# Modulation rows loaded once in two halves, token sums in four banks, lows and squares moved between engines

### What does this kernel compute?

```
FFN_DIM = 2816
def modulate(h, shift, scale):
    return h * (1 + scale) + shift
def swiglu(h, w_gate, w_up, w_down):
    return (jax.nn.silu(h @ w_gate) * (h @ w_up)) @ w_down
```

### Which lines change?

- A unit is now half a row (128 x 512). The first halves of all 40 rows are loaded in the up stage, the second halves in the down stage, into four buffers. A unit is multiplied for the context (`cond_half(h, 1)`) and then for the latent stream (`cond_half(h, 0)`); `add_halves` adds the two halves. In the third network all units of the up stage are multiplied for both streams, those of the down stage for the context only in the first 8 rows. Half the conditioning is loaded and passed through silu in each stage.
- The token sums of the two parts lie in four PSUM banks instead of two and are made interleaved, before the first `classic` product is finished.
- The low parts of the activations are made by POOL for 8 tiles and by DVE for 14 (before 4 and 18).
- In networks 0 to 2 the squares are taken by ACT into PSUM, and DVE adds them (before, DVE squared and added).

```diff
-ACT_BY_POOL = 4
-LAT_ROWS = 40
-CTX_ROWS = (40, 40, 8)
-CTX_AT = ((3, 6, 6, 6, 7, 7, 5), (8, 5, 6, 6, 6, 6, 3), (4, 4, 0, 0, 0, 0, 0))
+LOW_BY_POOL = (0, 1, 2, 4, 7, 10, 13, 16)
+LOW_BY_DVE = tuple(f for f in range(FT) if f not in LOW_BY_POOL)
+EARLY_LOWS = 2
+FFN_ROWS = 40
+UNIT_ROWS = 2 * FFN_ROWS
+ADA_BUFFERS = 4
+DOWN_UNITS = ((4, 6, 6, 6, 6, 6, 6), (8, 6, 6, 6, 6, 5, 3), (4, 6, 6, 6, 6, 6, 6))
+CTX_FROM_LAST = 8
...
+        def t_place(part, i):
+            return ps[:, 4 + 2 * part + (i in (2, 3)), :]
+
+        def cond_half(h, q):
+            return ps[:, 4 + 2 * h + q, :]
+
+        def cond_halves(h):
+            return ps[:, 4 + 2 * h:6 + 2 * h, :]
...
-            def ada2_row(f, k, op, buffers):
-                e.wait_ge(ada2_done, op + 1)
-                e.dma_start(buffers[op % 2][:, :], ada_d[bass.ds(ADA_H + LAT_ROWS * f + k, 1)].rearrange("a p n -> p (a n)"))\
-                    .then_inc(ada2_landed[op % 2], 16)
+            def unit(f, u, b, buffers):
+                h = u // FFN_ROWS if isinstance(u, int) else 0
+                e.wait_ge(ada2_done, UNIT_ROWS * f + u + 1)
+                e.dma_start(buffers[b][:, :], ada_d[bass.ds(ADA_H + FFN_ROWS * f + u - FFN_ROWS * h, 1), :,
+                                                    2 * T * h:2 * T * h + 2 * T].rearrange("a p n -> p (a n)"))\
+                    .then_inc(ada2_landed[b], 16)
...
                 e.wait_ge(chunk_done, 1 + m0 - (0 if f else OUT))
-                e.dma_start(ada_up[0][:, :], cond_d[:, 0, :]).then_inc(cond_in, 16)
+                e.dma_start(cond_first[:, :, :], cond_d[:, :, 0:2 * T]).then_inc(cond_in, 16)
+                for q in range(2):
+                    unit(f, q, q, ada_up)
                 load(m1, RING, W8, wu_d, row0 + 2 * CLASSIC)
                 e.wait_ge(norm_split, 4 + H_SPLITS + 2 * KT * (f + 1))
-                e.wait_ge(c_silu, 2 * LAYERS + 2 * f + 1)
                 for q in range(2):
-                    ada2_row(f, q, op0 + q, ada_up)
+                    unit(f, 2 + q, 2 + q, ada_up)
                     for q in range(2):
-                        k = 2 * (n - 1) + q
-                        ada2_row(f, k, op0 + k, ada_up) if isinstance(n, int) else ada2_pair_row(k, q)
...
+                e.wait_ge(ada2_done, ADA_BUFFERS + UNIT_ROWS * f + FFN_ROWS)
+                e.dma_start(cond_second[:, :, :], cond_d[:, :, 2 * T:4 * T]).then_inc(cond_in, 16)
                 e.wait_ge(chunk_done, 1 + d0)
-                e.dma_start(ada_down[0][:, :], cond_d[:, 1, :]).then_inc(cond_in, 16)
+                for u in range(ADA_BUFFERS):
+                    unit(f, FFN_ROWS + u, u, ada_down)
-                k = 0
+                u = FFN_ROWS + ADA_BUFFERS
                 for o in range(KT - 1):
-                    for _ in range(CTX_AT[f][o]):
-                        ada2_row(f, k, op0 + LAT_ROWS + k, ada_down)
-                        k += 1
-                    if o + 2 < KT:
-                        for j in range(RING):
+                    for j in range(RING):
+                        for _ in range((j + 1) * DOWN_UNITS[f][o] // RING - j * DOWN_UNITS[f][o] // RING):
+                            if u < UNIT_ROWS:
+                                unit(f, u, u % ADA_BUFFERS, ada_down)
+                                u += 1
+                        if o + 2 < KT:
                             e.wait_ge(lo_done, d0 + RING * (o + 2) + j + 1)
                             down_load(o + 2, j)
...
                 def turn_b12(part):
-                    if part:
-                        e.wait_ge(t_split, 8 * f + 4)
-                    e.activation(both(ps[:, 4, :], 2), plain_h[:, 2 * part:2 * part + 2, T:2 * T], ACT.Copy)\
+                    e.activation(both(ps[:, 4 + 2 * part, :], 2), plain_h[:, 2 * part:2 * part + 2, T:2 * T], ACT.Copy)\
                         .then_inc(b_turned, 1)
 
-                def t_highs(part, names):
-                    for i in names:
-                        e.wait_ge(t_summed, 8 * f + 4 * part + (3, 1, 2, 4).index(i) + 1)
-                        e.activation(th[i][:, 2 * part:2 * part + 2, :], both(ps[:, 5 if i in (3, 2) else 4, :], 2), ACT.Copy)\
+                def t_highs(first, last):
+                    for k in range(first, last):
+                        part, i = T_ORDER[k]
+                        e.wait_ge(t_summed, 8 * f + k + 1)
+                        e.activation(th[i][:, 2 * part:2 * part + 2, :], both(t_place(part, i), 2), ACT.Copy)\
                             .then_inc(t_high, 1)
-                t_highs(0, (3, 1, 2, 4))
+                turn_b12(1)
+                t_highs(0, 4)
                 e.wait_ge(chunk_done, 1 + m0 + 1)
                 a11(0, 0)
                 a12(0, 0)
+                t_highs(4, 8)
                 classic(0)
+                e.wait_ge(t_split, 8 * f + 8)
                 sum_high(0, 0, 2)
                 sum_high(0, 0, 3)
-                turn_b12(1)
-                t_highs(1, (3, 1, 2, 4))
+                e.wait_ge(cond_in, 16 * LAYERS + 32 * f + 16)
+                e.activation(cond_halves(0), cond_first[:, :, :], ACT.Silu).then_inc(c_silu, 1)
                 e.wait_ge(chunk_done, 1 + m0 + 3)
                 sum_high(0, 0, 1)
                 sum_high(0, 0, 4)
                 classic(1)
                 a22(0, 0)
-                e.wait_ge(cond_in, 16 * LAYERS + 32 * f + 16)
-                e.wait_ge(t_split, 8 * f + 8)
-                e.activation(cond_bank(0), ada_up[0][:, :], ACT.Silu).then_inc(c_silu, 1)
+                e.wait_ge(c_silu, 2 * LAYERS + 2 * f + 1)
...
                 e.wait_ge(cond_in, 16 * LAYERS + 32 * f + 32)
-                e.activation(cond_bank(0), ada_down[0][:, :], ACT.Silu).then_inc(c_silu, 1)
+                e.wait_ge(lo_sum, 5 * NS * (f + 1))
+                e.activation(cond_halves(1), cond_second[:, :, :], ACT.Silu).then_inc(c_silu, 1)
+                def square(o):
+                    e.wait_ge(emptied_d, 4 + d0 + RING * o + RING)
+                    if not (isinstance(o, int) and o == 0):
+                        e.wait_ge(squares_added, (KT - 1) * f + o)
+                    e.activation(both(ps[:, 3, :], 2), xk(o, 2), ACT.Square).then_inc(tile_squared, 1)
...
                 before_high, behind_high, rest = steps
-                e.wait_ge(mod_ready, (9, 14, 19)[f])
                 for j in range(RING):
                     c = j + AHEAD
+                    if j == 1:
+                        square(KT - 2)
+                        e.wait_ge(mod_ready, (9, 14, 19)[f])
                     before_high(j)
...
-                for t in range(ACT_BY_POOL):
-                    e.wait_ge(tile_high, FT * f + t + 1)
-                    e.tensor_tensor(al[:, t, :], act[:, t, :], ah[:, act_high_at(t), :].bitcast(F32), ALU.subtract)\
-                        .then_inc(tile_low_p, 1)
+                def tile_lows(*tiles):
+                    for t in tiles:
+                        e.wait_ge(tile_high, FT * f + t + 1)
+                        e.tensor_tensor(al[:, t, :], act[:, t, :], ah[:, act_high_at(t), :].bitcast(F32), ALU.subtract)\
+                            .then_inc(tile_low_p, 1)
+
+                tile_lows(0, 1, 2)
                 e.sem_inc(lo_done, 2 * NS)
-                for c in range(AHEAD):
-                    split(d0 + c, c, WD[c])
+                split(d0, 0, WD[0])
+                tile_lows(4)
+                split(d0 + 1, 1, WD[1])
+                tile_lows(7, 10)
+                split(d0 + 2, 2, WD[2])
+                tile_lows(13, 16)
...
-            def modulate2(op, parity, lap, k, q, buffers):
-
-                row = buffers[parity][:, :]
-                e.wait_ge(ada2_landed[parity], 16 * lap + 16)
-                e.scalar_tensor_tensor(out=row, in0=row, scalar=1.0, in1=cond_bank(0), op0=ALU.mult, op1=ALU.mult,
-                                       accum_out=mod[:, bass.ds(ADA_H + k, 1), q]).then_inc(ada2_done, 1)
+            def unit(f, u, b, lap, h, k, buffers, context=True):
+
+                steps = UNIT_ROWS * f + u if context else None
+                row = buffers[b][:, :]
+                first = halves_of_mod[:, bass.ds(k, 1), :] if h == 0 else mod[:, bass.ds(ADA_H + FFN_ROWS * f + k, 1), :]
+                e.wait_ge(ada2_landed[b], 16 * lap + 16)
+                if context:
+                    e.scalar_tensor_tensor(out=ada_scratch[:, :], in0=row, scalar=1.0, in1=cond_half(h, 1), op0=ALU.mult,
+                                           op1=ALU.mult, accum_out=first[:, 0, 1:2]).then_inc(ada2_step, 1)
+                    e.wait_ge(ada2_step, steps + 1)
+                e.scalar_tensor_tensor(out=row, in0=row, scalar=1.0, in1=cond_half(h, 0), op0=ALU.mult, op1=ALU.mult,
+                                       accum_out=first[:, 0, 0:1]).then_inc(ada2_done, 1)
+
+            def add_halves(f, k0, k1):
+                here = mod[:, ADA_H + FFN_ROWS * f + k0:ADA_H + FFN_ROWS * f + k1, :]
```

(175 more changed lines are left out.)

5 lines of the change are left out of this document (removed).

### Where does the old version spend its time?

The page is one execution under the profiler, slowest core; times in us unless marked ns, Lnnn a source line. Parts: engine busy times, 40 slices in busy tenths (PEclk is TensorE's granted clock), DMA queues, the critical chain, the costliest instruction groups (busy, mean ns, idle before and its releaser), DMA issues.

```text
span 2280.8 us, 45932 instructions
## 1 busy us (share of the span) xinstructions
PE 2161.9 (95%) x15636; PEld 2022.8 (89%) x15644; DVE 1315.6 (58%) x2574; ACT 1248.6 (55%) x2280; POOL 1459.8 (64%) x891
## 2 busy tenths in 40 slices
PE   8999999999799998699999988799999999999999
PEld 8999999999799976678999867699988988999999
DVE  6643476535677776677777756677773621233313
ACT  5455554555788831235888611688852423565444
POOL 6865888579588743323777533377864554548997
PEclk9999999999999999799999999899999999999999
DMA  8943488434366556511556466266644432325555
GB/s 294 280 149 108 155 285 269 153 112 160 121 222 220 200 184 233 210 60 56 211 206 219 162 243 242 81 231 220 221 171 131 155 112 93 102 93 176 185 183 158
DMA packets 125094, 402.78 MB, mean 177 GB/s; under 512 B 14632, under 2 KB 23336, under 8 KB 124592
## 3 DMA queue, kind: packets, MB, share of 16 engines
q1 hardware_dynamic: 124976, 401.21, 51.6%
HBM read 393.54 MB, written 1.05 MB: 173 GB/s over the span
## 4 chain that ended last, share of the span: by engine, by line
PE 70%; DVE 11%; DMA 8%; issue 4%; ACT 4%; POOL 4%; SPq 0%; DVEq 0%; POOLq 0%; ACTq 0%
PE ps L2838 8%; PE ps L2840 8%; PE ps L2839 8%; PE ps L2540 8%; PE ps L2541 8%; PE ps L2542 8%; DMA ada_down<-in_ada_dram 6%; POOL w_low L1443 3%; DVE ada_down L1694 3%; PE ps L2933 2%; PE ps L2934 2%; PE ps L2935 2%; DVE act_low L2169 2%; PE ps L2589 1%; PE ps L2590 1%
## 5 line engine op out<-in xcount | busy, mean ns | idle before, releaser
L1443 POOL TENSOR_TENSOR w_low<-raw,w_high 128x1024 fp32r<-128x1024 f32 (+3 forms) x422 | 929.8, 2220 | 591.4 <-ACT w_high L749 587.2
L749 ACT ACTIVATE w_high<-raw 128x1024 fp32r<-128x1024 f32 (+3 forms) x415 | 401.1, 971 | 628.6 <-DMA raw<-in_wd_dram 187.3
L2540 PE MATMUL ps<-h_high,w_high 128*128 128x256 f32 (+2 forms) x1448 | 427.7, 295 | 3.3 <-POOL w_low L1443 2.6
L2541 PE MATMUL ps<-h_low,w_high 128*128 128x256 f32 (+2 forms) x1448 | 418.2, 289 | 0.0
L2542 PE MATMUL ps<-h_high,w_low 128*128 128x256 f32 (+2 forms) x1448 | 418.1, 289 | 0.0
L2838 PE MATMUL ps<-t_high,w_high 128*128 128x256 f32 x960 | 269.9, 281 | 20.7 <-ACT hn L1087 20.4
L2933 PE MATMUL ps<-act_high,w_high 128*128 128x512 f32 (+1 forms) x594 | 229.1, 386 | 62.0 <-POOL w_low L1443 53.1
L2540 PEld LDWEIGHTS ps<-h_high,w_high 128*128 128x128 f32 x1448 | 272.9, 188 | 11.7 <-POOL w_low L1443 2.7
L2541 PEld LDWEIGHTS ps<-h_low,w_high 128*128 128x128 f32 x1448 | 273.2, 189 | 5.2
L2542 PEld LDWEIGHTS ps<-h_high,w_low 128*128 128x128 f32 x1448 | 273.3, 189 | 5.0
L2839 PE MATMUL ps<-t_low,w_high 128*128 128x256 f32 x960 | 269.2, 280 | 0.0
(11 more groups left out here) (303 smaller groups left out, 5350.9 us busy)
## 6 DMA issues: line engine op xcount, KB each, us to landing
raw<-in_w_dram SPq DMA_DIRECT2D x216, 512.0 KB, 3.5
raw<-in_wu_dram SPq DMA_DIRECT2D x176, 512.0 KB, 4.5
ada_up<-in_ada_dram SPq DMA_DIRECT2D x120, 512.0 KB, 3.7
ada_down<-in_ada_dram SPq DMA_DIRECT2D x88, 512.0 KB, 4.3
raw<-in_wd_dram SPq DMA_DIRECT2D x64, 384.0 KB, 4.4
raw<-in_wd_dram SPq DMA_DIRECT2D x64, 320.0 KB, 5.1
ada<-in_ada_dram SPq DMA_DIRECT2D x24, 512.0 KB, 5.0
raw<-in_wv_dram SPq DMA_DIRECT2D x24, 408.0 KB, 5.6
```

The costliest lines, as they stand in the source:

```text
L749: e.activation(wh[:, c % RING, at_:at_ + w], raw[:, c % RING, 0:w], ACT.Copy).then_inc(hi_done, 1)
L1443: e.tensor_tensor(wl[:, c % RING, at_:at_ + w], raw[:, c % RING, 0:w], wh[:, c % RING, at_:at_ + w].bitcast(F32), ALU.subtract).then_inc(l ...
L2540: e.matmul(ps[:, bank, to:to + n], wh[:, j, w], hi, start=(first and t == tiles[0]), stop=False)
L2541: e.matmul(ps[:, bank, to:to + n], wh[:, j, w], low, start=False, stop=False)
```

### How long did it take before?

| | |
|---|---|
| median of 3 runs | 2281.93 us (2281.37 to 2296.45) |
| profiled execution: its time, its span | 2282.57 us, 2280.8 us |
| PE busy | 2161.9 us, 95% |
| DVE, ACT, POOL busy | 58%, 55%, 64% |
| DMA, mean rate over the span | 177 GB/s, 402.78 MB |
| chain that ended last | PE 70%, DVE 11%, DMA 8%, issue 4%, ACT 4%, POOL 4% |

### What happened to the run time?

New time over old: 0.9718, so faster.

The changed kernel takes 2222.61 us (2218.95 to 2229.58, 4 runs) against 2284.05 us; the ratio is 0.9718, with an interval of 0.9672 to 0.9765. The profiled executions' spans are 2217.2 and 2280.8 us, 63.6 us apart. The trace divides them by stage.

| stage | before, us | after, us | difference |
|---|---|---|---|
| start to the first up stage | 591.0 | 595.2 | +4.2 |
| up 1, 2, 3 | 212.5, 219.4, 212.7 | 207.7, 209.4, 216.3 | -4.8, -10.0, +3.6 |
| down 1 | 165.6 | 129.5 | -36.1 |
| down 2 | 158.9 | 131.1 | -27.8 |
| down 3 | 125.1 | 129.5 | +4.4 |

What follows compares the result with a forecast made beforehand. The prediction took TensorE to bound the kernel nearly everywhere except the first two down projections, where rows and weights came late. It summed 49 + 15 + 6 - 3 = 67, so 2282 - 67 = 2215 us, between 2190 and 2246.

Steps and rivals of the forecast that it cites:

- 49 us: First two down projections: at the third stage's matmul pace, 132 and 120 us become 103 and 100, saving 29 + 20 us.
- 15 on what stood beside it: Heads and tails of the down stages: shared activation lows and squares off VectorE were estimated to save 15 us more.
- The reason I named first, half the bytes: First two down stages: loading each row once instead of twice halves the rows' bytes; priced within the 49 us.
- Token sums: 6 us forecast: TensorE's waits for the first kept product, 20.4 us in three, should shrink by 6 us with token sums interleaved.
- The charge of 3 us: Third down stage's 40 half rows and 0.3 us more per up pair, mostly hidden in VectorE's idle time: 3 us lost.
- The rival by which the kernel would have come to 2290 us: Up loops: half passes costing nearly whole ones add 144 us in 60 pairs, about half hidden; no separate chance given.
- Forecast 67: Whole kernel: total saving in us, the sum 49 + 15 + 6 - 3, taken from 2282 us.

### Why was the prediction right?

**The main cause, as forecast: the first two down stages were held by the loads of modulation rows, not by TensorE.** They took 165.6 and 158.9 us, the third, with 8 rows, 125.1. The forecast put 49 us on this, by the third stage's pace, and 15 on what stood beside it; in the traces these two stages became 63.9 us shorter, which is the whole of the 63.6 us between the profiled executions (the other differences cancel). What held them was the rows' round trip with two rows in flight: a row landed after 4.3 us (median) and VectorE's pass took 1.2, so six rows took three times 5.5 = 16.5 us to issue, as the queue shows. With the four weight loads of an output tile behind them in the same queue, and an addition on VectorE behind the rows, a tile took 18.8 us instead of TensorE's 15. With four buffers of whole rows in place of two, and the kernel before otherwise untouched, six rows took 10.5 us, the stages 126.4 and 126.6 us, and the kernel 2219.0 us (ratio 0.9685, 0.9651 to 0.9719, against 0.9718 for the whole change).

**The reason I named first, half the bytes, was a cure, but of the round trip and not of bandwidth, and not the only one.** The forecast named half the bytes and four buffers together and did not price them apart. With whole rows and four buffers the DMA engines moved 310 GB/s, where it was 229, without harm. With half of each row left out and two buffers the kernel took 2238.9 us, ratio 0.9788: fewer bytes land sooner (3.1 us instead of 4.3). Moving the rows among the weights, alone, gave a ratio of 0.9931. With two half-row buffers in the changed kernel instead of four it took 2226.5 us, ratio 0.9748, and the two stages 138.9 and 131.7 us against 129.5 and 131.1. So depth is enough by itself, but half the bytes in the new order need it little.

**The step that failed: "with the activation lows shared by POOL and VectorE, and the squares off VectorE, I estimate 15 us more".** This term stood for the starts and ends of the two stages, outside the stretches that the 49 us were read from. The size came out, 49 + 15 = 64 for both stages against 63.9 measured, but by luck: the 49 were too small, the lows cost time, and the squares were worth nothing. The 49 went by 4.44 matmuls per us from the third stage, where all have 512 columns, but some of those in the first two stages have 256. Before, the first two of these lines are from the first stage (823 to 955 us), the last is all that the same line of the kernel has in the third (1700 to 1780 us); the columns are the second number of the shape:

```profile
L2933 PE MATMUL ps<-act_high,w_high 128*128 128x512 f32 x135 | 54.5, 404 | 13.4 <-POOL w_low L1443 13.4
L2933 PE MATMUL ps<-act_high,w_high 128*128 128x256 f32 x17 | 6.3, 369 | 5.1 <-POOL w_low L1443 5.1
L2933 PE MATMUL ps<-act_high,w_high 128*128 128x512 f32 x118 | 45.9, 389 | 0.0
```

From the start of the same matmul to the start of the same matmul, these stretches took 133.5 and 119.7 us and the third stage 97.1 and 95.4, not 103 and 100. So 60.7 us were lost in them, and only 13.7 at the starts and ends. With only the rows' part of the change the two stages took 125.4 and 125.3 us, 73.8 less than before, which is all of that but 0.6. The shared lows then gave back 4.2 to 5.8 us in each of three stages: put back alone, they brought the stages from 129.5, 131.1 and 129.5 to 125.3, 125.3 and 125.2 us, and the kernel to 2208.8 us (ratio 0.9653, with an interval that overlaps the whole change's). VectorE's `act_low` took 1737 ns on average with 8 of 22 lows on POOL, and 821 ns with POOL making the first four only; where POOL was idle one took 676 to 682 ns. I had counted tiles and not asked whether the two engines hold each other up, though the trace before has lows of 678 ns at the median and 2327 ns at the longest. The Trainium skill, page "SBUF — State Buffer", section "Who interferes with whom", says that a VectorE instruction with two SBUF inputs contends with a GpSimd instruction that reads SBUF. This case's traces agree: 33 of the changed kernel's 42 lows on VectorE took 1.77 to 2.34 us, each beside a subtraction on POOL. The squares made no difference: the down stages are 125.3 us with them on ACT or on VectorE.

**Token sums: 6 us forecast, about 12 found.** Where the matmuls run at the usual pace (885 in 100 us), up stages with the old sums take 212.5 and 212.7 us before and 212.4 to 212.9 with the rows' part alone, and with the new ones 207.7 to 209.4: some 3.9 us less in each of three. TensorE's waits for the first kept product, 20.4 us, are gone, and 7.6 us for the low parts of the weight sums stand in their place. The up stages of the traces show this gain; the kernel's times do not. With the rows' part alone, and so the old sums, the kernel took 2206.2 us (2204.92 to 2217.28), and with all of the change but the shared lows 2208.8 us (2191.76 to 2214.78).

**The charge of 3 us: wrong place.** The forecast charged 3 us for more passes on VectorE, in the third down stage and in the up stages. The third down stage takes 40 half rows at no cost (125.2 us with the lows put back, 125.1 before); its 4.4 us come from the shared lows. A pair of the up stages has four passes of 676 to 687 ns where it had two of 1209, each with 82 ns behind it: 0.47 us more a pair, not the 0.3 forecast. VectorE's idle time before one addition there fell from 56.3 to 34.2 us, and the stages did not get longer (212.4 to 212.9 us with the rows' part alone, 212.5 and 212.7 before). The rival by which the kernel would have come to 2290 us, half passes that cost nearly a whole pass, did not come about.

**The sum, term by term, between the profiled executions.** Forecast 67, measured 63.6: the rows were worth 73.8 and not 64 (+9.8), the token sums and the pace of the up stages 11.2 and not 6 (+5.2), the lows cost 14.3 where 3 were charged for other things (-11.3), and the parts ahead of the first up stage and behind the last down stage were 7.1 us longer, which the forecast put at nothing. The part ahead took 590.6 to 600.5 us in the eight traces, so much of this is spread. That the forecast lay so near is luck in part: a term too small stood beside one that was left out.

### What carries over to other kernels?

Where an in-order queue serves two streams, count for each what it needs in flight: items per period times round trip over the period. Here six rows in 15 us with a round trip of 5.5 us need 2.2, and two were there; four was enough. If doubling the buffers is possible, try that first: it was a change of a few lines here and took 71.5 us from the two stages, where the redesign of the loads took 73.8. Before two engines share a series of SBUF-to-SBUF operations, look in the trace for how long one takes beside the other and alone; here it more than doubled on one of them, and the sharing was a loss. And when a change has four parts, run the parts: in the traces two of them brought the time down here, one did nothing and one cost 14 us.

### What did the runs show that I had not expected?

- Two buffers are not enough where the round trip is long: here the kernel with two buffers of whole rows in the down stages took 2290.8 us, and with four 2219.0 us. The Trainium skill, page "Trainium Kernel Development and Optimization", section "Best Practices", says to double-buffer. By these two times that was too few in this case.
- While VectorE ran nine activation lows in a row, one of POOL's weight lows took 7.27 us (the activation lows put back), where one of the same size took 1.58 us earlier in the stage. So the delay goes either way.
- The same up loop runs at two paces with a granted clock of 1.00 in both, for a whole stage at a time and in changing stages. In the kernel before, 100 us of the first and of the second up stage (window and its length, busy us and instructions of PE, PEld, DVE, ACT and POOL, granted clock, DMA share, GB/s):

```profile
620.00:720.00 100.00, 100.00 (x885) 100.00 (x884) 77.19 (x148) 87.81 (x181) 80.43 (x64) 1.00 0.61 218
1100.00:1200.00 100.00, 100.00 (x852) 100.00 (x851) 74.97 (x143) 84.02 (x171) 77.02 (x61) 1.00 0.61 215
```

885 or 852 matmuls in 100 us: 4%, or 7 us in an up stage. It was the second up stage before (219.4 us) and the third after (216.3), the first two with four buffers of whole rows (220.0 and 220.4), and none with the lows put back. Stages at the same pace were compared above, but one such stage more or less moves a kernel's time by 7 us. What sets the pace, and whether it makes the spread of one kernel's times (2191.76 to 2214.78 us with the lows put back), was not tried and stays open.
